# Keys and cached keys of a hybrid attention layer turned by DMA in place of TensorE

## The edit

The transposes of projected keys (`kt`) and cached keys (`ct`) leave TensorE, and their evictions leave VectorE: SyncE issues a DMA transpose from `ktokb` to `kT` and from `cst` to `kTc`. GpSimd's next cast into `ktokb`, and its load of cached values into `cst`, wait for that transfer. VectorE sums the eight blocks of a cached unit in twos first; TensorE adds the even block to its odd neighbour in one matmul and then the sums of two to the later blocks in three, where it had seven. The first weight unit has a semaphore for each of its four column blocks. The carried sums are zeroed only where they are read. At the seam between the sequences two output tiles are finished behind the first projections of the next sequence, and one weight load moves there too.

```diff
     def kt_group(s, h, g):
-        hold = {}
-
         def tr():
-            hold["use"] = pj_bank()
-            add("kt", s=s, h=h, g=g, use=hold["use"], x=dict(src=ready[("v", s, h, 4 * g + 3)]))
-
-        def evac():
-            add("kt_ev", s=s, h=h, g=g, use=hold["use"])
-            ready[("k", s, h, g)] = hold["use"]
-        return [("pe!", 0.5, tr), ("ev", 0.7, evac)]
+            add("kt", s=s, h=h, g=g, n=tick("turned"), x=dict(src=ready[("v", s, h, 4 * g + 3)], z=last_z.get((s, h - 2))))
+            ready[("k", s, h, g)] = kt_done["n"] = count["turned"]
+        return [("bg", 0.0, tr)]
...
             for cu in range(NCU):
...
-                def tr(cu=cu, hold=hold):
-                    hold["use"] = pj_bank()
-                    add("ct", s=s, h=h, g=cu, use=hold["use"])
-
-                def evac(cu=cu, hold=hold):
-                    add("ct_ev", s=s, h=h, g=cu, use=hold["use"])
-                    ready[("kc", s, h, cu)] = hold["use"]
-                    add("cload", s=s, h=h, g=cu, j=1, use=hold["use"])
-                out.append([("pe", 0.5, tr), ("ev", 0.7, evac)])
+                def tr(cu=cu):
+                    add("ct", s=s, h=h, g=cu, x=dict(z=last_z.get((s, h - 1))))
+                    ready[("kc", s, h, cu)] = h + 1
+                    add("cload", s=s, h=h, g=cu, j=1, n=h + 1)
+                out.append([("bg", 0.0, tr)])
...
                     for k, it in enumerate(cg):
-                        ex.insert(min(len(ex), (6 if hw < NH - 1 else 3) + 3 * k), it)
-                    ex.insert(3, [("ev", 0.0, lambda hw=hw: cache_keys(hw))])
+                        ex.insert(min(len(ex), (9 + 3 * k) if hw < NH - 1 else 6 + 2 * k), it)
+                    ex.insert(3 if hw < NH - 1 else 1, [("ev", 0.0, lambda hw=hw: cache_keys(hw))])
...
-                nh = (first_of[hw + 1] - 2 if hw + 1 < NH else S) - start
+                nh = (first_of[hw + 1] - 2 if hw + 1 < NH else S - 2) - start
...
-            if done[j] == len(cl):
+            if done[j] == len(cl) and (nxt is None or j < 7):
                 load_next(u.slot)
...
-            if k > 0:
+            if k > 0 and (nxt is None or k < len(outs) - 1):
                 add("out_fin", x=outs[k - 1])
...
-                plan_xin(s, order[k], 0, 0 if k < 4 else 64)
+                plan_xin(s, order[k], 0, 0 if k < 4 else 16)
...
-            for it in prj:
+            for k, it in enumerate(prj):
                 run_pieces(it)
+                if k in (1, 2):
+                    add("out_fin", x=late_outs[k - 1])
+                if k == 3:
+                    load_next(MU[(s - 1, 7)].slot)
...
# TensorE
-                elif p.kind == "kt":
-                    w.wait_ge(s_kvb, x["src"])
-                    w.wait_ge(free[u.b], u.k)
-                    for q in range(8):
-                        ins = e.transpose(out=pst3(u.b)[:, q, :], in_=ktokb[:, q, :], identity=ident_bf[:])
-                    ins.then_inc(full[u.b], 1)
-                elif p.kind == "ct":
-                    w.wait_ge(s_c[p.g], 16 * (2 * p.h + 1))
-                    w.wait_ge(free[u.b], u.k)
-                    for q in range(8):
-                        ins = e.transpose(out=pst3(u.b)[:, q, :], in_=cst[p.g][:, q, :], identity=ident_bf[:])
-                    ins.then_inc(full[u.b], 1)
...
-                            for g2 in range(G - 1):
-                                ng = G - 1 - g2
-                                ins = e.matmul(zt[0:K, off + (g2 + 1) * qn:off + G * qn].rearrange("p (g q) -> p g q", g=ng),
-                                               lhsT=negones[:, 0:K],
-                                               rhs=sp[:, off + g2 * qn:off + (g2 + 1) * qn].unsqueeze(1).to_broadcast([128, ng, qn]),
-                                               start=False, stop=True, skip_group_check=True)
+                            if G > 1:
+                                zg = zt[:, off:off + G * qn].rearrange("p (k j q) -> p k j q", j=2, q=qn)
+                                sg = sp[:, off:off + G * qn].rearrange("p (k j q) -> p k j q", j=2, q=qn)
+                                ins = e.matmul(zg[:, :, 1, :], lhsT=negones[:], rhs=sg[:, :, 0, :], start=False, stop=True,
+                                               skip_group_check=True)
+                                w.wait_ge(s_pre, un["pre"])
+                                for k in range(G // 2 - 1):
+                                    ng = G - 2 * k - 2
+                                    ins = e.matmul(zt[:, off + 2 * (k + 1) * qn:off + G * qn].rearrange("p (g q) -> p g q", g=ng),
+                                                   lhsT=negones[:],
+                                                   rhs=un["in"][:, 256 + k * qn:256 + (k + 1) * qn].unsqueeze(1).to_broadcast([128, ng, qn]),
+                                                   start=False, stop=True, skip_group_check=True)
...
# VectorE
-                elif p.kind == "kt_ev":
-                    w.wait_ge(full[u.b], u.f)
-                    e.tensor_copy(out=kT[p.h % 2][:, p.g * 1024:(p.g + 1) * 1024], in_=pst(u.b)).then_inc(free[u.b], 1)
-                elif p.kind == "ct_ev":
-                    w.wait_ge(full[u.b], u.f)
-                    e.tensor_copy(out=kTc[p.g][:, :, :].rearrange("p g c -> p (g c)"), in_=pst(u.b)).then_inc(free[u.b], 1)
...
+                            e.tensor_tensor(out=I[:, 256:512].rearrange("p (k q) -> p k q", q=qn), in0=sg[:, :, 0, :], in1=sg[:, :, 1, :],
+                                            op=ALU.add).then_inc(s_pre, 1)
...
# GpSimd
-                    e.memset(acc[p.n % 2][0][:], 0.0)
-                    e.memset(acc[p.n % 2][1][:], 0.0)
-                    e.memset(acc[p.n % 2][2][:], 0.0).then_inc(s_zero, 1)
+
+                    a0, a1, a2 = acc[p.n % 2]
+                    if x["kind"] == "p":
+                        e.memset(a0[:, :].rearrange("p (k t) -> p k t", k=4)[:, 0:4:3, :], 0.0)
+                        e.memset(a1[:, 256:384], 0.0)
+                        e.memset(a2[:, 128:256], 0.0).then_inc(s_zero, 1)
+                    else:
+                        e.memset(a0[:, 0:DS], 0.0)
+                        e.memset(a1[:, 0:DS], 0.0).then_inc(s_zero, 1)
                 elif p.kind == "kv_ev":
                     sl = p.n % 2
                     w.wait_ge(free[p.use.b], p.use.k + 1)
+                    w.wait_ge(s_turn, 16 * x["kt"])
                     e.tensor_copy(out=ktokb[:, p.tt % 8:p.tt % 8 + 2, :], in_=kvst[sl][:, 0, :, :])
...
                 elif p.kind == "cload":
-                    w.wait_ge(full[p.use.b], p.use.f)
+                    w.wait_ge(s_cturn[p.g], 16 * p.n)
                     e.dma_start(out=cst[p.g][:], in_=cvv[:, NPB - GS * (p.g + 1):NPB - GS * p.g, p.h, :]).then_inc(s_c[p.g], 16)
...
# SyncE
+                elif p.kind == "kt":
+
+                    if x["z"] is not None:
+                        w.wait_ge(full[x["z"].b], x["z"].f)
+                    w.wait_ge(s_kvb, x["src"])
+                    e.dma_start_transpose(out=kT[p.h % 2][:, p.g * 1024:(p.g + 1) * 1024].rearrange("p (q t) -> p q t", q=8),
+                                          in_=ktokb[:, :, :].rearrange("p q d -> p (q d)")).then_inc(s_turn, 16)
+                elif p.kind == "ct":
+                    if x["z"] is not None:
+                        w.wait_ge(full[x["z"].b], x["z"].f)
+                    w.wait_ge(s_c[p.g], 16 * (2 * p.h + 1))
+                    e.dma_start_transpose(out=kTc[p.g][:, :, :], in_=cst[p.g][:, :, :].rearrange("p q d -> p (q d)")).then_inc(s_cturn[p.g], 16)
```

More of the change, by code:

```diff
@@ L338, in build_nc @@
     ready = {}
+    kt_done = {"n": 0}
+    last_z = {}
     kvb_at = {}
@@ L548, in a1 @@
             p["z"] = z_bank(p["i"] % 2, p["n1"] > 512)
+            last_z[(s, p["h"])] = p["z"]
             if p["first"]:
@@ L551, in a1 @@
                 chain["u"] = 0
-                add("zero", n=chain["n"], s=s, x=dict(hn=count["norm"]))
+                add("zero", n=chain["n"], s=s, x=dict(hn=count["norm"], kind=p["kind"]))
             p["chain"] = chain["n"]
@@ L565, in logw @@
                     count["acc"] = count.get("acc", 0) + 1
-                    if len(un["groups"]) > 1:
-                        un["tmp0"] = count.get("tmp", 0)
-                        count["tmp"] = count.get("tmp", 0) + int(np.log2(len(un["groups"])))
+                if len(un["groups"]) > 1:
+                    un["pre"] = tick("pre") + 1
             count["logw"] = count.get("logw", 0) + (2 if p["n1"] > 512 else 1)
@@ L798, in plan_out @@
                 add("xload", x=outs[k + NO - 2])
[L799 to L806, removed]
+        if nxt is None:
+            add("out_fin", x=outs[-1])
+        assert not norm_q and not norms and not xin
+        return outs[-2:] if nxt is not None else []
     def run_pieces(pieces):
@@ L882, in build_nc @@
         s_kvb = sem("kv_bf16")
+        s_turn = sem("keys_turned")
```

(40 more changed lines are left out.)

19 lines of the change are left out of this document (8 added, 11 removed).

## The program it belongs to

```python
h = rmsnorm(x, norm_g)                      # x (B, T, 1024)
q, k, v, ga, u, gb, mg = split(h @ w_in)    # 8 heads x 128
# stick-breaking attention, keys strictly before the query
z = einsum('bqhd,bkhd->bhqk', q, k) * 128 ** -0.5
log_1m = where(mask, log_sigmoid(z) - z, 0)
after = cumsum(log_1m, reverse) - log_1m
a = where(mask, exp(log_sigmoid(z) + after), 0)
att = einsum('bhqk,bkhd->bqhd', a, v)
# prompt: k, v are new; sample: k, v are cache (4096) and new (64)
pb = multi_scale_pool(u) @ w_pool * pool_scale
m = sigmoid(mg_a) * ((att * silu(ga)) @ w_br_a) + sigmoid(mg_b) * ((pb * silu(gb)) @ w_br_b)
y = rmsnorm(x + m @ w_out, final_g)
# outputs: y, k, v and the last 15 rows of u, for prompt and sample
```

## Where the time went without the edit

| what | value |
|---|---|
| time, median of 3 runs | 2108.91 us (2103.76 to 2111.39) |
| the profiled execution, its time and span | 2103.03 us, 2101.5 us |
| TensorE matmul busy | 1911.4 us (91%) |
| TensorE weight load busy | 1023.2 us (49%) |
| ScalarE busy | 1211.4 us (58%) |
| VectorE busy | 885.0 us (42%) |
| GpSimd busy | 716.3 us (34%) |
| share of TensorE in the chain that ended last | 78% |
| mean granted clock of TensorE | 0.977 to 0.981 on the eight cores |

### Its profile

The page is one execution under the profiler, slowest core; times in us unless marked ns, Lnnn a source line. Parts: engine busy times, 40 slices in busy tenths (PEclk is TensorE's granted clock), DMA queues, the critical chain, the costliest instruction groups (busy, mean ns, idle before and its releaser), DMA issues.

```text
span 2101.5 us, 38323 instructions; the slowest of 8 cores (2085.5 to 2101.5 us)
## 1 busy us (share of the span) xinstructions
PE 1911.4 (91%) x11572; PEld 1023.2 (49%) x11784; DVE 885.0 (42%) x1637; ACT 1211.4 (58%) x2097; POOL 716.3 (34%) x1150
## 2 busy tenths in 40 slices
PE   4899989999997899999889889998999978899998
PEld 2555545555553344454455545555555533444443
DVE  3435444444443312365544635454544424221226
ACT  4687777777776633212267667786777857211124
POOL 1425434343332233320153635445343232223210
PEclk9999999999998999999999999999999999999999
DMA  8661342342343366559554455437365562234228
GB/s 201 82 79 29 44 56 36 51 56 36 51 60 51 38 123 109 87 118 226 188 68 62 61 63 70 54 56 83 56 73 70 73 74 29 28 36 41 21 72 269
DMA packets 327613, 162.14 MB, mean 77 GB/s; under 512 B 240572, under 2 KB 312252, under 8 KB 327416
## 3 DMA queue, kind: packets, MB, share of 16 engines
q0 software_dynamic: 238208, 63.45, 32.7%
q1 hardware_dynamic: 89208, 96.22, 15.2%
HBM read 171.77 MB, written 51.30 MB: 106 GB/s over the span
## 4 chain that ended last, share of the span: by engine, by line
PE 78%; issue 6%; DMA 5%; ACT 4%; DVE 4%; POOL 3%; DVEq 0%; POOLq 0%; ACTq 0%; SPq 0%; another core or an unknown queue 0%
PE psP L944 14%; PE psZ L1100 11%; PE psP L955 9%; PE psP L1100 8%; PE psP L984 5%; PE psZ L1025 5%; PE psO L1083 5%; PE psZ L1054 5%; PE psZ L1038 5%; PE psO L1100 3%; DMA W<-w_in 2%; DMA y_p<-o 2%; PE psZ L1112 1%; POOL S L1445 1%; PE psP L993 1%
## 5 line engine op out<-in xcount | busy, mean ns | idle before, releaser
L944 PE MATMUL psP<-hT,W 128*128 128x512 bf16 (+1 forms) x1745 | 394.2, 359 | 24.4 <-DVE qT L1253 8.6
L1325 DVE TENSOR_TENSOR acc<-acc,SP 128x512 bf16<-128x512 bf16 (+3 forms) x584 | 254.6, 436 | 368.8 <-ACT SP L1179 326.0
L1171 ACT ACTIVATE E<-psZ 128x1024 f32<-128x1024 f32 (+3 forms) x344 | 304.9, 886 | 130.2 <-PE psZ L1028 67.0
L1187 ACT ACTIVATE AT<-psZ 128x512 bf16<-128x512 f32 (+2 forms) x344 | 188.4, 548 | 146.6 <-PE psZ L1054 133.5
L955 PE MATMUL psP<-W,hT 128*128 128x256 bf16 x2048 | 258.4, 273 | 4.8 <-DVE qT L1253 3.9
L944 PEld LDWEIGHTS psP<-hT,W 128*128 128x128 bf16 x1792 | 160.5, 99 | 192.1 <-issue 38.7
L1054 PE MATMUL psZ<-acc,negones 128*128 128x512 bf16 (+3 forms) x576 | 199.8, 347 | 52.5 <-DVE acc L1325 49.9
L955 PEld LDWEIGHTS psP<-W,hT 128*128 128x128 bf16 x2048 | 198.1, 98 | 61.0 <-issue 9.6
L1038 PE MATMUL psZ<-SP,negtri 128*128 128x512 bf16 (+2 forms) x584 | 213.0, 369 | 8.5 <-ACT SP L1179 6.8
L1179 ACT ACTIVATE SP<-E 128x512 bf16<-128x512 f32 (+2 forms) x344 | 200.9, 584 | 0.2
L1416 POOL CAST ktokb<-kvst 128x256 bf16<-128x256 f32 x128 | 59.6, 466 | 409.3 <-DVE kvst L1266 409.0
(11 more groups left out here) (159 smaller groups left out, 2742.0 us busy)
## 6 DMA issues: line engine op xcount, KB each, us to landing
W<-w_in POOLq DMA_DIRECT2D x128, 256.0 KB, 8.3
k_p<-kvst SPq DMA_DIRECT2D x128, 128.0 KB, 1.9
v_p<-kvst SPq DMA_DIRECT2D x128, 128.0 KB, 2.0
xt<-xp SPq DMA_DIRECT2D x32, 512.0 KB, 4.4
o<-xp SPq DMA_DIRECT2D x32, 512.0 KB, 6.2
y_p<-o SPq DMA_DIRECT2D x32, 512.0 KB, 6.5
xs<-xp SPq DMA_DIRECT2D x16, 512.0 KB, 10.2
cst<-ck POOLq DMA_DIRECT2D x32, 256.0 KB, 6.7
```

Of the source, the lines that this page charges most:

```text
L944: ins = e.matmul(ps[u.b][:, 0:p.wd], lhsT=W[p.u.slot][:, kc, col, :], rhs=hT[:, kc, p.t0:p.t0 + p.wd], start=kc == 0, stop=kc == KC - 1)
L1171: e.activation(out=E[i % 2][0:K, a:b], in_=psZ[z.b // 2][0:K, a:b], func=AF.Exp).then_inc(s_e, 1)
L1187: e.activation(out=ATb[0:K, a:c], in_=psZ[z.b // 2][0:K, a:c], func=AF.Exp).then_inc(free[z.b], 1)
L1325: e.tensor_tensor(out=un["out"][0:K, a0:a0 + n], in0=un["in"][0:K, a0:a0 + n], in1=sp[0:K, off:off + n], op=ALU.add).then_inc(s_acc, 1)
```

## Forecast, written ahead of the run

The prediction took TensorE as the limit in the attention stretches. From 2108.9 us it took 78 of TensorE time and 5 at start and seam, and gave back 18: 2044 us, range 2010 to 2095.

## Measured

New time over old: 0.9865, so faster.

The changed kernel takes 2079.45 us against 2106.34 for the kernel before, a ratio of 0.9865 with a 95% interval of 0.983 to 0.990: 27 us less (28 by the ratio), where 62 to 65 had been forecast.

What follows compares the result with a forecast made beforehand.

Steps and rivals of the forecast that it cites:

- 78 us of TensorE time off the path: Attention: 39.4 us of key transposes, 26.7 of three fewer sum matmuls per cached unit and 11.8 of idle time go.
- Idle time ahead of the transposes, 11.8 us: TensorE's idle time ahead of cached and new keys' transposes, 7.3 and 4.5 us, goes with them.
- 18 us given back, with each transpose mostly hidden: Attention: ScalarE's chain in the last heads, VectorE's sums in twos and GpSimd's waits for landings take back 18 us.
- TensorE as the limit: Attention: TensorE busy 197.40 and 196.85 of 210 us, so removed matmul time shortens the end nearly one for one.
- Start and seam, 5 us: Kernel start, released by the key column alone, and seam between sequences, with two output tiles moved: about 5 us less.
- The way to the other side: SyncE's queue: slow DMA transposes delay stores, full staging stops VectorE and TensorE, 64 x 2.5 us, 2186 us; slower 0.15.

## Looking back

### Why the prediction was right in direction, and wrong in size and cause

The forecast was that the matmuls and waits that leave TensorE shorten the kernel nearly one for one, 83 us, less 18 for what ScalarE, VectorE and the new waits take back. The direction was right and the range held the time; but the gain, 27 us for 62 forecast, was less than half, and its source was another one, so that the time lies in the range by luck rather than by the mechanism.

The main cause of the measured gain is not the DMA transposes but the rest of the change. With new and cached keys both turned on TensorE again and all else kept, the kernel took 2072.59 us, 0.9841 [0.982, 0.9861] of the kernel before, against 0.9865 [0.983, 0.990] for the whole change. What the transposes by DMA saved, 10 to 14 us, was taken back by stops of TensorE that they brought, some 13 us; both are told below. Of that rest three parts are priced, each roughly. The seam between the sequences alone gave 0.9952 [0.9901, 1.0003], 10 us, and its output stage fell from 68.7 to 60.1 us. The last head's plan alone, with cached keys loaded earlier and turned at other places and the filling spread over two pairs fewer, gave 0.9955 [0.9918, 0.9993], 9.5 us. Taking the sums in twos back cost 4 us, within the noise. If they add up, these are 24 of 33 us. The other 9, with the smaller zeroes, the first weights and the later places of the cached turns in the other heads among them, were not tried singly and stay unassigned.

**The step that failed first: 78 us of TensorE time off the path.** It was summed from the rows' busy times, which count every matmul to its end, while the next one starts before that. Eight transposes of 128 columns last 0.61 us in the trace, but the matmul after them starts 0.45 us after the first; the seven sums of a cached unit take 0.76 us to the next line's start, the four that replace them 0.43. At other units the four wait for VectorE's sums and take 0.56 us in the mean. The work removed was thus 28.7 us of transposes and 7 to 10.6 of sums, 36 to 39 us, not 66. On a core with all its records TensorE's busy time fell from 1929.2 to 1886.5 us, 42.7, which is near that and far from 66, though busy time also moves with the granted clock and with the other edits. On the page of the slowest core this is not to be seen, since 212 of its matmuls before have no record.

**Idle time ahead of the transposes, 11.8 us.** It was credited to the DMA, as part of the 78. The larger part, 7.3 us ahead of the cached keys' transposes, nearly all of it waiting for their load, goes without any DMA transpose: with all keys still turned on TensorE and the loads and turns in their new places in the plan, 0.2 us was left.

**The step that failed second: 18 us given back, with each transpose mostly hidden.** The landings, 3.6 and 4.3 us at the median, were indeed short. But GpSimd, which waits for a landing before it loads cached values, has the zeroes of the next chain behind that wait. On every core TensorE stood still twice for 5.6 to 7.3 us in the second attention, and the granted clock was 0.62 to 0.83 in the 8 us after each stop. The second attention's idle time on TensorE rose from 59.1 to 74.5 us. With the zeroes issued one chain ahead, and GpSimd waiting for the landings as long as ever, the kernel took 2058.04 us, by the ratios 22 us less than the change; the same edit in the kernel before gave 12, nearly all in the first attention. The stops are thus the change's own, and in the second attention, where that edit gave 14 us in the changed kernel and 1 in the kernel before, they cost some 13.

**TensorE as the limit.** That matmul time shortens the end nearly one for one is only partly so even where TensorE is busy 94% of the time, as in the stretch of the first attention that the forecast read it from (197.40 of 210 us). With the zeroes out of the way, turning 512 key tiles by DMA was worth 10 to 14 us of its 28.7: over the two attentions it took 29 us off TensorE's busy time and added 15 us to its idle time. In part the transposes had filled gaps in which TensorE otherwise waits for the sums through ScalarE and VectorE; that wait was 40.2 us with the keys on TensorE, 53.6 with them on the DMA. With the zeroes as the change has them it is the same: in the first attention, against the run with all keys on TensorE, the DMA took 8.1 us off its busy time (587.4 to 579.3) and added 6.3 us to its idle time (46.1 to 52.4).

**Start and seam, 5 us.** Right in kind and too small: the start fell from 80.4 to 77.6 us, and with the seam alone the output stage won 8.6 us and the projections behind it lost 1.8. The last head's plan, which the prediction put at nothing, brought 9.5 us.

**The way to the other side.** The feared way, by which stores queue behind slow transposes until the full staging buffers stop VectorE, hardly came up: VectorE waited 10.3 us in all for stores of values, where the page before shows no such wait. The harm came through GpSimd's program order. SyncE's queue seems to have had a part in it: with the new keys alone turned on TensorE, and so no transpose of theirs ahead on that queue, GpSimd's longest wait for turned cached keys fell from 9.0 to 5.7 us and the stops went.

### What to carry to other kernels

Price removed matmuls by the distance between starts in the timeline, not by a row's duration, and check the count of matmuls against that of weight loads before busy times of two profiles are compared. When work moves to a DMA, look at what stands behind the new wait in the waiting engine's program, not only at the latency: here memsets of 0.63 us in all, behind a landing of 5.48 us, stopped TensorE twice on every core and took back about what the DMA had saved. And when a change has several parts, put the headline part back alone; here the other parts carried the gain.

### What was not expected of the hardware

The 64 transposes of 256 KB (128 x 1024 elements of two bytes) added 67,584 packets to the hardware queue (89,208 to 156,792) and 16.8 MB (96.22 to 113.01): 1,056 packets each, of about 250 bytes. On core 5 a transpose holds SyncE's queue for 1.2 to 1.3 us at the median and for up to 5.2, and lands after 3.1 us at the earliest, 12.5 at the latest. The Trainium skill, "Advanced Engine Details and Errata", section "X-Bar Transpose (TRN2)", has it that such transfers are as fast as regular ones, at 350 to 400 GB/s. The trace agrees so far that at the median one lands no later than a load of cached values of its size (3.6 and 4.3 against 5.7 us), though that load comes from HBM; at the page's rate 256 KB would be an estimated 0.7 us, which no single transfer here comes near.

A few microseconds of idle TensorE cost more than themselves: at one of the stops the granted clock was 1.00 in the 7 us up to it, 0.90 in the 8 us that hold it and 0.67, partly the lower level of 1.2 GHz, in the next 8. Over the whole span the cores of the change have 0.975 to 0.980, those of the run with all keys on TensorE 0.980 to 0.988.
